# Where the group norm of an RWKV-7 layer takes its mean: from v ahead of the recurrence, or from y behind it

**Profiler page.** One profiled execution on the slowest core, in us unless ns is written; L12 is line 12 of the kernel. 1 busy time (PEld: TensorE's weight loads), 2 busy tenths in 40 slices (PEclk: granted clock), 3 DMA queues, 4 the chain that ended last, 5 costly groups with the idle time before them and its releaser, 6 DMA issues. The chain is left out here.

```text
span 3352.5 us, 53586 instructions
## 1 busy us (share of the span) xinstructions
PE 3041.6 (91%) x23833; PEld 2440.9 (73%) x23833; DVE 1347.0 (40%) x1721; ACT 624.2 (19%) x996; POOL 944.4 (28%) x640
## 2 busy tenths in 40 slices
PE   7999588888769999999999979968879999999998
PEld 6887377666747888888887767745548788888887
DVE  6333255555441622313224636636642531313232
ACT  4111222223230200001012122134440300001000
POOL 4342133333213323333323222211103233233321
PEclk9999598889879999999999989989999999999999
DMA  5331200000012111111113222221202111111111
GB/s 196 96 115 60 69 22 15 22 22 9 3 48 95 53 44 56 37 59 39 56 39 100 75 74 66 82 88 77 76 22 99 51 40 55 44 57 41 54 41 66
DMA packets 236269, 198.17 MB, mean 59 GB/s; under 512 B 7494, under 2 KB 219580, under 8 KB 234760
## 3 DMA queue, kind: packets, MB, share of 16 engines
q1 hardware_dynamic: 235288, 194.08, 18.3%
q10 hardware_dynamic: 272, 0.63, 0.1%
q0 software_dynamic: 480, 0.03, 0.0%
HBM read 155.35 MB, written 39.37 MB: 58 GB/s over the span
## 5 line engine op out<-in xcount | busy, mean ns | idle before, releaser
L211 POOL CAST w_hi_b<-w_raw_b 128x1024 fp32r<-128x1024 f32 (+2 forms) x195 | 187.8, 963 | 1529.8 <-PE ps L236 1358.7
L236 PE MATMUL ps<-h_hi_f,w_hi_b 128*128 128x512 f32 x1664 | 517.4, 392 | 19.0 <-DVE h_lo_f L453 10.0
L236 PE MATMUL ps<-h_lo_f,w_hi_b 128*128 128x512 f32 x1664 | 515.6, 391 | 0.0
L236 PE MATMUL ps<-h_hi_f,w_lo_b 128*128 128x512 f32 x1664 | 515.4, 391 | 0.0
L213 POOL TENSOR_TENSOR w_lo_b<-w_raw_b,w_hi_b 128x1024 fp32r<-128x1024 f32 (+2 forms) x195 | 430.6, 2208 | 15.6
L236 PEld LDWEIGHTS ps<-h_hi_f,w_hi_b 128*128 128x128 f32 x1664 | 313.7, 189 | 88.0 <-issue 18.1
L236 PEld LDWEIGHTS ps<-h_lo_f,w_hi_b 128*128 128x128 f32 x1664 | 314.6, 189 | 65.7
L236 PEld LDWEIGHTS ps<-h_hi_f,w_lo_b 128*128 128x128 f32 x1664 | 314.3, 189 | 65.8
L1796 DVE TENSOR_TENSOR x_res<-x_res,ps 128x1024 f32<-128x1024 f32 x64 | 78.1, 1221 | 365.0 <-PE ps L236 365.0
L236 PE MATMUL ps<-act_hi,w_hi_b 128*128 128x512 f32 x704 | 217.3, 390 | 2.5 <-DVE act_lo L1791 2.5
L236 PE MATMUL ps<-act_hi,w_lo_b 128*128 128x512 f32 x704 | 216.8, 389 | 0.0
(11 more groups left out here) (307 smaller groups left out, 4902.6 us busy)
## 6 DMA issues: line engine op xcount, KB each, us to landing
w_raw_b<-in_w_gate_up SPq DMA_DIRECT2D x88, 512.0 KB, 3.8
w_raw_b<-in_w_down SPq DMA_DIRECT2D x32, 384.0 KB, 3.5
w_raw_a<-in_a_w_in SPq DMA_DIRECT2D x23, 512.0 KB, 4.7
u_dram<-evac_a SPq DMA_DIRECT2D x23, 512.0 KB, 3.1
w_raw_b<-in_w_down SPq DMA_DIRECT2D x32, 320.0 KB, 3.2
x_dram<-x_res SPq DMA_DIRECT2D x2, 4096.0 KB, 14.2
w_raw_b<-in_w_out SPq DMA_DIRECT2D x16, 512.0 KB, 7.1
x_res<-x_dram SPq DMA_DIRECT2D x2, 4096.0 KB, 12.2
```

The source lines that it names most:

```text
L211: self.nc.gpsimd.tensor_copy(self.whi[:, r, 0:tiles, :], raw).then_inc(self.w_hi, 1)
L236: mm = nc.tensor.matmul(bank[:, 2 * slot + j, 0:n], w[:, k, :], h[:, k, j * n:(j + 1) * n], start=(k == 0 and a == 0 and b == 0), stop=(k ...
```

**Timings so far.**

| what | value |
|---|---|
| time, median of 3 runs | 3337.57 us (3334.23 to 3354.34) |
| profiled execution, its own time | 3354.34 us |
| profiled execution, span | 3352.5 us |
| TensorE matmul, busy | 3041.6 us, 91% |
| TensorE weight load, busy | 2440.9 us, 73% |
| VectorE, busy | 1347.0 us, 40% |
| ScalarE, busy | 624.2 us, 19% |
| GpSimd, busy | 944.4 us, 28% |

**Task.**

```python
    def step(state, inp):
        r_t, w_t, k_t, v_t, kk_t, a_t = inp
        sa = jnp.einsum('bhvk,bhk->bhv', state, -kk_t)
        state = (state * w_t[:, :, None, :]
                 + sa[..., None] * (kk_t * a_t)[:, :, None, :]
                 + v_t[..., None] * k_t[:, :, None, :])
        return state, jnp.einsum('bhvk,bhk->bhv', state, r_t)
...
    mean = jnp.mean(y, -1, keepdims=True)
    var = jnp.mean(jnp.square(y - mean), -1, keepdims=True)
    yn = ((y - mean) * lax.rsqrt(var + GN_EPS)).reshape(bsz, t, D_MAIN)
    yn = yn * lnx_g.astype(f32) + lnx_b.astype(f32)
    bonus = jnp.sum(rh * kh * r_k.astype(f32), -1, keepdims=True) * vh
    out = (yn + bonus.reshape(bsz, t, D_MAIN)) * g.astype(f32)
```

**Change tried.**

`v` is transposed like the other inputs, without centring. Once `y` of a pair is complete, TensorE sums it over each head with the constant `pairsum` into the PSUM banks 6 and 7 (stage `mean`), VectorE subtracts a 64th of that from `y` in place (stage `centre`), and ScalarE's square waits for it.

```diff
-        "centre": (r == c) - np.float32(1 / HD) * ((r // HD) == (c // HD)),
...
                     elif stage == "kk_bc":
                         pe.wait_ge(kk_rn, p + 1)
+                        if p >= 2:
+                            pe.wait_ge(gn_centred, p - 1)
                         self.spread(small[:, 1, :], 3).then_inc(kk_bc, 1)
...
                 def group_norm(p, stage):
-                    if stage == "sum":
-                        pe.wait_ge(gn_sq, p + 1)
+                    if stage == "mean":
+                        pe.wait_ge(y_added, STEPS * (p + 1))
                         pe.wait_ge(g_act, min(p + 2, PAIRS))
                         pe.wait_ge(gn_scaled, p)
+                        if p + 2 < PAIRS:
+                            pe.wait_ge(kk_ms, p + 3)
+                        side_halves([(self.const("pairsum"), y[:, p % 2, :])], gn_mean)
+                    elif stage == "sum":
+                        pe.wait_ge(gn_sq, p + 1)
...
-                                out = ps[:, 2 + i, (2 * m + t) * P:(2 * m + t + 1) * P]
-
-                                if src is v:
-                                    mm = mmul(out, v[:, f, c:c + P], self.const("centre"), start=True, stop=True)
-                                else:
-                                    mm = nc.tensor.transpose(out, src[:, f, c:c + P], ident)
+                                mm = nc.tensor.transpose(ps[:, 2 + i, (2 * m + t) * P:(2 * m + t + 1) * P], src[:, f, c:c + P], ident)
...
-                gn_work = {(1, 5): "sum", (2, 1): "bc"}
+                gn_work = {(1, 1): "mean", (1, 5): "sum", (2, 1): "bc"}
...
-                for stage in ("sum", "bc"):
+                for stage in ("mean", "sum", "bc"):
                     group_norm(PAIRS - 1, stage)
...
                 def group_square(p):
-                    act.wait_ge(y_added, STEPS * (p + 1))
+                    act.wait_ge(gn_centred, p + 1)
...
-                    if stage == "ms":
+                    if stage == "centre":
+                        dve.wait_ge(gn_mean, p + 1)
+                        stt(out=yp, in0=side, scalar=-1.0 / HD, in1=yp, op0=ALU.mult, op1=ALU.add).then_inc(gn_centred, 1)
+                    elif stage == "ms":
...
-                gn_work = {(1, 5): ("ms",), (2, 2): ("scale",), (2, 3): ("out",)}
+                gn_work = {(1, 2): ("centre",), (1, 5): ("ms",), (2, 2): ("scale",), (2, 3): ("out",)}
...
-                for stage in ("ms", "scale", "out"):
+                for stage in ("centre", "ms", "scale", "out"):
                     group_norm(PAIRS - 1, stage)
```

More of the change, by code:

```diff
@@ L832, in phase_rwkv @@
             y_local, y_done, y_added = sem("y_local"), sem("y_done"), sem("y_added")
-            gn_sq, gn_sum = sem("gn_sq"), sem("gn_sum")
+            gn_mean, gn_centred, gn_sq, gn_sum = sem("gn_mean"), sem("gn_centred"), sem("gn_sq"), sem("gn_sum")
             gn_ms, gn_rn, gn_bc, gn_scaled, pair_done = sem("gn_ms"), sem("gn_rn"), sem("gn_bc"), sem("gn_scaled"), sem("pair_done")
```

**Effect.** The kernel now needs 1.3% more time.

| what | before | after |
|---|---|---|
| first comparison, median of 4 runs each | 3338.89 us (3334.23 to 3354.34) | 3386.73 us (3378.7 to 3389.9) |
| later, on one chip, median of 16 and 6 runs | 3346.22 us (3334.2 to 3356.78) | 3385.96 us (3380.12 to 3391.27) |

The changed kernel is slower: the ratio was 1.0129, with a 95% interval of 1.0105 to 1.0152, in the first comparison, and 1.0117 (1.0094 to 1.0141) in the later one. The changed kernel's time is the same in both. The kernel before differs by 7 us, because its executions scatter over 23 us, whereas those of the changed kernel scatter over 13.

What follows compares the result with a forecast made beforehand. Layer 0's recurrence, a loop through TensorE, ScalarE and VectorE in program order, was taken to bound the cost: 4.6 us for each of five pairs (23 us) plus 4.7 at the end, 28 us, less 4 absorbed, gave 3361 us (3348 to 3376).

Steps and rivals of the forecast that it cites:

- The mean on TensorE: Two float32 products in four passes ahead of the next level's product: about 1.75 us a pair at full clock.
- The centring and the square in the loop: ScalarE's square waits for VectorE's 1.23 us centring, so the next copy to `um` comes 2.8 us later per pair.
- The end, behind the last pair: Mean and centring stand unhidden between the last sum to `y` and the square: about 3.5 + 1.2 = 4.7 us.
- I take off 4 us for what later levels absorb: In the recurrence, 4 us off the 28 us total, as TensorE has other pieces to do while waiting.
- The change removes nothing worth counting: `v`'s four centring passes took 0.61 us together; transposes on the same shape replace them, so no saving counted.
- The rival of the prediction: Mean at lower clock in every pair, nothing absorbed: 37 us more, 3375 us; chance 0.19 for over 1% slower.

**Why the prediction was right in its direction and wrong in its size.**

The prediction said 3361 us, in a range of 3348 to 3376, and the changed kernel took 3386.7 us. It forecast a cost of about 24 us, and measured was one of 48 us in the first comparison and 40 us (31 to 47) in a larger one.

**The main cause.** ScalarE's square of `y` now waits for VectorE's centring, and it stands in ScalarE's list ahead of the copy to `um` that the inversion loop needs. In each of five pairs this stops the loop for 2.8 us, 13.8 us in all, and TensorE, which then has next to nothing to do, continues at a lower clock, which costs 7.9 us more. The kernel before with only an operation of the centring's size and that wait took 3376.6 us against 3350.8, and with the square moved one level later 3361.4 us. The whole change with the square moved took 3367.9 us instead of 3386. In the three traces with the long wait the broadcast behind it was slow in all twelve pairs that have both; in the five without it, in two of twenty.

**The mean on TensorE, forecast at 1.75 us a pair: right.** With the products alone the first step of the loop grew by 8.3 us over five pairs, 1.7 us each, and the kernel took 3356.4 us, 5.6 us (1.7 to 11.7) more than before.

**The centring and the square in the loop, forecast at 2.8 us a pair: right.** The time from the second to the third addition to `xx` grew from 14.1 to 27.9 us over five pairs, 2.8 us each. The forecast came from adding the centring and the square to the end of the copy ahead of them in VectorE's list. The Trainium skill (PSUM — Partial Sum Buffer, section Engine vs sequencer instructions) says that ScalarE's, VectorE's and GpSimd's queues are strict FIFO. The trace agrees for ScalarE: TensorE had finished the product to be copied at 710.36 us, but the square ahead of the copy waited for the centring, which ended at 712.06 us, and the copy to `um` started only at 713.06 us, right behind the square.

**The end, behind the last pair, forecast at 4.7 us: right.** VectorE waited 3.55 us for the mean and centred for 1.23 us, 4.8 us.

**The step that failed: "I take off 4 us for what later levels absorb, because TensorE has other pieces to do while it waits".** Nothing was absorbed, and the prediction had no term for what the wait does to the clock. TensorE's other pieces stand behind the product that waits for `um`, so it could not take them up, and it worked 0.69 us of 3.40. When it went on, the granted clock fell: 1.00 in that stretch, 0.66 in the next. So the step from the third to the fourth addition, in which the change put no work at all, grew from 20.1 to 28.0 us over five pairs; 6.4 us of that are the broadcast of `small_r` for the pair to come, whose passes took 16.2 us instead of 9.8. The sum had -4 us where the traces have +8. With the terms as measured it would have been 7.5 + 13.8 + 7.9 + 4.8 = 34 us.

**"The change removes nothing worth counting": also wrong, the other way.** The prediction took the transposes of `v` to cost what the centring products cost, being of the same shape. But a product is two passes and a transpose one: the passes of `v` went from 96 to 48 and from 16.9 to 10.4 us, and a step of the loop in which nothing else was changed became 0.22 us shorter. Over the 18 other steps that have such passes and lie outside the 34 us, that is an estimated 4 us less, so that 30 us are explained.

**The rival of the prediction** reached 3375 us by letting the mean's own products run at the lower clock. The clock did matter, but in work behind the wait that the change does not touch, and the rival left that out.

**The starting point.** The prediction counted from 3337.6 us, the median of three executions. The later 31 executions of before, in two sets, had medians of 3350.8 and 3346.2 us. Of the 48 us of the first comparison, about 8 are this.

What stays open is some 10 us between the 30 us that the terms give and the 40 us of the medians. The terms are read from traces, and the spans of the two pairs of traces differ by 26 and by 36 us, 31 on average. Both traces of before are of slow executions, 3354.3 and 3354.9 us against medians of 3346 and 3351 in the later sets. Why before also has executions down to 3334 us, and what they do differently, no trace shows.

**What to carry to other kernels.**

When an off-path operation gets a new wait, look in its engine's list at what stands behind it: an operation that had run for nothing in idle time can hold up the next link of a loop, and moving it one link later gave back 15 and 18 us here without taking any work away. Where such a wait stops a loop that TensorE runs in, reckon with the lower clock in the stage behind the wait as well, even if the change leaves it alone; here that added 8 us to 14. When one instruction form replaces another on the same shape, count its passes in the rows, and do not go by the shape. Three executions are few for a base: this kernel's own scatter of 23 us is as large as the effect forecast.

**What the runs showed of the hardware that was not expected.**

TensorE's granted clock fell after a wait of 2.7 us for ScalarE, and the passes behind it took 421 ns (median) instead of 273. So long a wait is not needed for it: with the square moved one level later and the mean in place, the same passes were slow in two pairs of four (3.1 us for the 32 instead of 2.0), though TensorE's longest wait in the 8 us before them was 0.7 us in all four pairs. With the same waits and without the mean they were slow in none. What decides it stays open.

A float32 product of the shape 128x128 shows as two passes and a float32 transpose of the same shape as one. A single pass takes the same time in both, 275 and 273 ns (medians): the four passes of two products took 0.61 us, the two of two transposes 0.38, both at the full clock.
